# A fused decoder layer on one core: first two weight chunks split by ranges of k, products of the high parts taken ahead of the low ones

### Which function is being tuned?

```python
c_act = jax.nn.silu(c)
mod = (c_act @ w_ada[l] + b_ada[l])[:, None, :]
sh1, sc1, gt1, sh2, sc2, gt2 = jnp.split(mod, 6, axis=-1)
h = rmsnorm(x, g_norm1[l]) * (1 + sc1) + sh1
(a_q, a_kv, i_q, i_k, i_w, b_q, ...) = split_cols(h @ w_in[l], IN_SPLITS)
```

### What does the change do?

Chunks 0 and 1 are split by ranges of k (k-tiles 0 to 4, then 5 to 7) in place of whole. Two new semaphores count the high and low parts of the first range. Tiles 0 and 1 take hi x hi products first, then w_lo x h_hi, then w_hi x h_lo. `h_full` for k-tiles 0 and 1 is made on DVE. The last `w_ada` tile of part 0 is added on DVE for shift only, and multiplied directly on PE for scale. Four `keep_busy` products remain of seven. The sum of part 1 moves to the end of tile 3's four k-tiles as before, with DVE's `add_part(1)` now behind all of part 0's `h_lo` and the low parts of the first range.

```diff
-            for kt in FIRST_KTS[0]:
+            for kt in range(2, 5):
                 hidden_full(kt)
...
-            def direct(q, k):
+            def direct(q, k, gs=(0, 1), last=False):
...
-            def mod_part(q):
+            def add_up(q, g, last=True):
...
+            def hi_hi(kt):
+
+                pe.wait_ge(h_hi_made, kt + 1)
+                for t in range(2):
+                    pe.matmul(query_ps[t][:], w_hi[0][:, kt, t * P:(t + 1) * P], h_hi[:, kt, :], start=kt == 0, stop=False)
+
+            def hi_lo(kt):
+
+                for t in range(2):
+                    pe.matmul(query_ps[t][:], w_lo[0][:, kt, t * P:(t + 1) * P], h_hi[:, kt, :], start=False, stop=False)
+
+            def lo_hi(kt):
+
+                pe.wait_ge(h_ready, kt + 1)
+                for t in range(2):
+                    mm = pe.matmul(query_ps[t][:], w_hi[0][:, kt, t * P:(t + 1) * P], h_lo[:, kt, :],
+                                   start=False, stop=kt == KT - 1)
...
             pe.wait_ge(xt_read, 1)
-            keep_busy(4)
-            mod_part(0)
-            keep_busy(3)
-            chunk_ready(0)
+            keep_busy(2)
+            pe.wait_ge(ada1_added, KT - 3)
+            add_up(0, 1, last=False)
+            direct(0, KT - 1, gs=(1,), last=True)
+            pe.wait_ge(ada1_added, KT - 2)
+            add_up(0, 0).then_inc(mod1_made, 1)
+            keep_busy(2)
+            pe.wait_ge(first_hi, 1)
+            for kt in range(0, 3):
+                hi_hi(kt)
+            pe.wait_ge(first_lo, 1)
+            for kt in range(0, 3):
+                hi_lo(kt)
+            for kt in range(3, 5):
+                hi_hi(kt)
+                hi_lo(kt)
             for kt in FIRST_KTS[0]:
-                for t in range(2):
-                    query_part(t, (kt,))
+                lo_hi(kt)
             pe.wait_ge(xt_read, KT)
             direct(1, 0)
-            pe.wait_ge(first_split, 1)
+            pe.wait_ge(first_lo, 2)
             query_part(2, FIRST_KTS[0])
+            query_part(3, range(0, 4))
+            pe.wait_ge(ada1_added, 2 * KT - 3)
+            add_up(1, 0)
+            add_up(1, 1).then_inc(mod1_made, 1)
+            query_part(3, range(4, 5))
+            chunk_ready(0)
+            hi_hi(5)
+            hi_lo(5)
+            hi_hi(6)
+            hi_lo(6)
+            lo_hi(5)
+            hi_hi(7)
+            hi_lo(7)
+            lo_hi(6)
+            lo_hi(7)
             chunk_ready(1)
-            query_part(3, range(0, 4))
-            mod_part(1)
-            query_part(3, range(4, 5))
-            for kt in FIRST_KTS[1]:
-                for t in range(2):
-                    query_part(t, (kt,))
             for t in range(2, 4):
                 query_part(t, FIRST_KTS[1])
...
-            make_hi(0, None)
+            def hi_part(n, q, done):
+
+                act.wait_ge(w_loaded[n], 16)
+                k0, k1 = FIRST_KTS[q][0], FIRST_KTS[q][-1] + 1
+                act.activation(w_hi[n][:, k0:k1, :], w_raw[n][:, k0:k1, :], ACT.Copy).then_inc(done, 1)
+
+            hi_part(0, 0, first_hi)
             act.wait_ge(xt_read, KT)
             act.wait_ge(amp_ready, 1)
             for kt in FIRST_KTS[0]:
                 hidden_hi(kt)
-                if kt == 2:
-                    make_hi(1, None)
+            hi_part(1, 0, first_hi)
+            for n in range(2):
+                hi_part(n, 1, w_hi_made[n])
...
+                    gs = slice(0, 1 if (q, k) == (0, KT - 1) else 2)
+                    total = ada1_sum[q][:, gs, :]
...
             add_part(0, range(2, KT))
             amplitude(0)
-            make_lo(0)
-            hidden_lo(0, 1)
-            hidden_lo(1, 2)
-            hidden_lo(2, 3)
-            add_part(1, range(1, 2))
-            hidden_lo(3, 4)
-            hidden_lo(4, 5)
...
+            dve.wait_ge(xt_read, 2)
+            dve.wait_ge(amp_ready, 1)
+            for kt in range(2):
+                dve.tensor_scalar(h_full[kt][:], x_T[:, kt, :], amp1[:, kt:kt + 1], shift1[:, kt:kt + 1],
+                                  ALU.mult, ALU.add).then_inc(h_full_dve, 1)
+            lo_part(0, 0, first_hi, 1, first_lo)
+            for kt in FIRST_KTS[0]:
+                hidden_lo(kt)
+            lo_part(1, 0, first_hi, 2, first_lo)
+            add_part(1, range(1, 5))
+            lo_part(0, 1, w_hi_made[0], 1, w_split[0])
+            add_part(1, range(5, KT))
+            lo_part(1, 1, w_hi_made[1], 1, w_split[1])
             amplitude(1)
             for kt in FIRST_KTS[1]:
-                hidden_lo(kt, kt + 1)
+                hidden_lo(kt)
```

More of the change, by code:

```diff
@@ L877, in _ @@
             pe.wait_ge(cols_ready, 2)
-            def direct(q, k):
+            def direct(q, k, gs=(0, 1), last=False):
+                n = len(FIRST_KTS[q])
                 dst, w = (sum_ps, SUM_W) if q == 0 else (last_ps, P)
                 pe.wait_ge(ada1_in[q][k], 16)
-                for g in range(2):
-                    for m in range(len(FIRST_KTS[q])):
+                for g in gs:
+                    for m in range(n):
                         pe.matmul(dst[g][:, m, :], ada1[q][k][:, g, m * P:(m + 1) * P],
-                                  c_act[:, k:k + 1].to_broadcast([P, w]), start=k == 0 and m == 0, stop=False)
+                                  c_act[:, k:k + 1].to_broadcast([P, w]), start=k == 0 and m == 0,
+                                  stop=last and m == n - 1)
             def keep_busy(n):
@@ L904, in turn_x @@
                 mm.then_inc(xt_made, 1)
-            def mod_part(q):
+            def add_up(q, g, last=True):
                 n = len(FIRST_KTS[q])
                 dst, w = (sum_ps, SUM_W) if q == 0 else (last_ps, P)
[L910 to L915, removed]
+                for m in range(n):
+                    mm = pe.matmul(dst[g][:, m, :], ada1_sum[q][:, g, m * P:(m + 1) * P], ones[:, 0:w],
+                                   start=False, stop=last and m == n - 1)
+                return mm
             def query_part(t, kts):
@@ L1756, in add_part @@
                         dve.wait_ge(ada1_added, k - N_DIRECT[q] + (KT - 2) * q)
-                        ins = dve.scalar_tensor_tensor(out=total, in0=ada1[q][k][:], scalar=c_act[:, k:k + 1],
+                        ins = dve.scalar_tensor_tensor(out=total, in0=ada1[q][k][:, gs, :], scalar=c_act[:, k:k + 1],
                                                        in1=total, op0=ALU.mult, op1=ALU.add)
@@ L1780, in _, with lo_part @@
             amplitude(0)
-            make_lo(0)
-            hidden_lo(0, 1)
-            hidden_lo(1, 2)
-            hidden_lo(2, 3)
-            add_part(1, range(1, 2))
-            hidden_lo(3, 4)
-            hidden_lo(4, 5)
-            dve.wait_ge(w_hi_made[1], 1)
-            for m, done in ((0, first_split), (1, w_split[1])):
-                dve.tensor_tensor(w_lo[1][:, :, m * P:(m + 1) * P], w_raw[1][:, :, m * P:(m + 1) * P],
-                                  w_hi[1][:, :, m * P:(m + 1) * P].bitcast(F32), ALU.subtract).then_inc(done, 1)
-            add_part(1, range(2, KT))
+            def lo_part(n, q, made, count, done):
+                dve.wait_ge(made, count)
+                k0, k1 = FIRST_KTS[q][0], FIRST_KTS[q][-1] + 1
+                dve.tensor_tensor(w_lo[n][:, k0:k1, :], w_raw[n][:, k0:k1, :], w_hi[n][:, k0:k1, :].bitcast(F32),
+                                  ALU.subtract).then_inc(done, 1)
+            dve.wait_ge(xt_read, 2)
[11 more added lines that the diff above has]
+            lo_part(1, 1, w_hi_made[1], 1, w_split[1])
             amplitude(1)
             for kt in FIRST_KTS[1]:
-                hidden_lo(kt, kt + 1)
+                hidden_lo(kt)
             dve.wait_ge(small_in, 16 * 5)
```

13 lines of the change are left out of this document (9 added, 4 removed).

### Where does the old version spend its time?

How to read it: one execution, slowest core, us unless ns; L and a number is a source line. 1 busy time by engine, 2 the same in 40 slices (tenths; PEclk the granted TensorE clock), 3 DMA queues, 4 the chain that set the end, 5 groups by cost and what they waited for, 6 DMA issues and landing times.

```text
span 1008.5 us, 12639 instructions
## 1 busy us (share of the span) xinstructions
PE 988.0 (98%) x4897; PEld 803.9 (80%) x4897; DVE 480.3 (48%) x822; ACT 380.4 (38%) x675; POOL 100.6 (10%) x138
## 2 busy tenths in 40 slices
PE   7999999999999999999999999999999999999997
PEld 4678988878877777788888888988888888888885
DVE  4654778833235335663746464743443343331323
ACT  5254432255465666642232232442322322221222
POOL 1510000000054422200000002000000000000401
PEclk9999999999999999999999999999999999999998
DMA  8875225412230201165465652123344434232312
GB/s 327 267 232 165 84 84 146 123 45 68 80 107 22 70 25 32 33 208 188 156 198 181 220 194 84 63 84 104 104 127 151 138 104 146 84 105 84 125 43 83
DMA packets 88162, 123.11 MB, mean 122 GB/s; under 512 B 4824, under 2 KB 69941, under 8 KB 87986
## 3 DMA queue, kind: packets, MB, share of 16 engines
q1 hardware_dynamic: 87442, 115.98, 35.5%
q0 software_dynamic: 528, 6.22, 2.0%
q10 hardware_dynamic: 144, 0.26, 0.1%
HBM read 119.77 MB, written 8.45 MB: 127 GB/s over the span
## 4 chain that ended last, share of the span: by engine, by line
PE 93%; issue 2%; POOL 1%; ACT 1%; DMA 1%; DVE 1%; SPq 0%; POOLq 0%; DVEq 0%
PE tile_ps L839 19%; PE tile_ps L841 18%; PE tile_ps L840 18%; PE t_ps L1065 2%; PE s_ps L1047 2%; PE o_ps L1094 2%; PE o_ps L1246 1%; PE o_ps L1247 1%; PE tile_ps L1246 1%; PE s_ps L1246 1%; PE t_ps L1246 1%; PE o_ps L1248 1%; PE tile_ps L1247 1%; PE s_ps L1247 1%; PE t_ps L1247 1%
## 5 line engine op out<-in xcount | busy, mean ns | idle before, releaser
L839 PE MATMUL tile_ps<-h_hi,w_hi 128*128 128x512 f32 x736 | 292.6, 398 | 0.6 <-ACT z L1362 0.2
L841 PE MATMUL tile_ps<-h_hi,w_lo 128*128 128x512 f32 x736 | 287.1, 390 | 0.0
L840 PE MATMUL tile_ps<-h_lo,w_hi 128*128 128x512 f32 x736 | 286.8, 390 | 0.0
L1727 DVE TENSOR_TENSOR w_lo<-w_raw,w_hi 128x2048 fp32r<-128x2048 f32 (+3 forms) x61 | 133.4, 2187 | 163.6 <-ACT w_hi L1355 163.6
L839 PEld LDWEIGHTS tile_ps<-h_hi,w_hi 128*128 128x128 f32 x736 | 138.2, 188 | 36.9 <-issue 8.2
L841 PEld LDWEIGHTS tile_ps<-h_hi,w_lo 128*128 128x128 f32 x736 | 138.1, 188 | 29.4
L840 PEld LDWEIGHTS tile_ps<-h_lo,w_hi 128*128 128x128 f32 x736 | 138.3, 188 | 27.0 <-issue 0.2
L1355 ACT ACTIVATE w_hi<-w_raw 128x2048 fp32r<-128x2048 f32 (+3 forms) x62 | 111.1, 1792 | 48.2 <-DMA w_raw<-in_w_in_dram 11.1
L1724 DVE TENSOR_TENSOR t_lo<-t_raw,t_hi 128x2048 fp32r<-128x2048 f32 (+1 forms) x15 | 32.7, 2183 | 85.9 <-ACT t_hi L1353 85.8
L1493 ACT ACTIVATE nl<-nl,cst 128x256 f32<-128x256 f32 (+3 forms) x81 | 43.1, 532 | 49.3 <-DVE cst L1924 49.2
L1353 ACT ACTIVATE t_hi<-t_raw 128x2048 fp32r<-128x2048 f32 (+1 forms) x15 | 27.0, 1800 | 81.7 <-PE s_ps L1248 53.5
(11 more groups left out here) (385 smaller groups left out, 1670.7 us busy)
## 6 DMA issues: line engine op xcount, KB each, us to landing
w_raw<-in_w_in_dram SPq DMA_DIRECT2D x31, 1024.0 KB, 5.4
w_raw<-in_w_gate_up_dram SPq DMA_DIRECT2D x22, 1024.0 KB, 7.2
ada<-in_w_ada_dram SPq DMA_DIRECT2D x12, 1024.0 KB, 5.6
t_raw<-in_w_down_dram SPq DMA_DIRECT2D x10, 1024.0 KB, 5.1
row_copies<-row_flat POOLq DMA_DIRECT2D x1, 5632.0 KB, 21.4
ada<-in_w_ada_dram SPq DMA_DIRECT2D x8, 640.0 KB, 12.1
ada<-in_w_ada_dram SPq DMA_DIRECT2D x8, 512.0 KB, 4.5
ada<-in_w_ada_dram SPq DMA_DIRECT2D x8, 384.0 KB, 9.4
```

What stands on the lines that cost most here:

```text
L839: pe.matmul(dst[0:mw, :], wh, x_hi[:, kx, :], start=start, stop=False)
L840: pe.matmul(dst[0:mw, :], wh, x_lo[:, kx, :], start=False, stop=False)
L841: mm = pe.matmul(dst[0:mw, :], wl, x_hi[:, kx, :], start=False, stop=stop)
L1727: dve.tensor_tensor(w_lo[s][:, 0:kt, 0:n_cols], w_raw[s][:, 0:kt, 0:n_cols], w_hi[s][:, 0:kt, 0:n_cols].bitcast(F32), ALU.subtract) \
```

### What were the times without the change?

| what | value |
|---|---|
| median of three runs | 1010.43 us |
| profiled execution, its own time | 1010.29 us |
| its span, first to last instruction | 1008.5 us |
| PE busy | 988.0 us (98%) |
| DVE, ACT, POOL busy | 480.3, 380.4, 100.6 us |
| mean granted TensorE clock | 0.996 of full speed |

### What was expected?

PE, busy for 98% of the span, was taken to bound the kernel. Everything behind chunk 4 moves by 4.2 + 0.25 = 4.45: 1010.29 - 4.45 + 0.14 = 1006.0 us, range 1004.9 to 1008.0.

### Faster or slower?

Run time went down by 0.51%.

| what | before | after |
|---|---|---|
| median on the same chip, five runs each | 1011.69 us (1010.35 to 1013.46) | 1006.46 us (1005.76 to 1007.30) |
| profiled execution, its own time | 1010.29 us | 1007.30 us |
| its span | 1008.5 us | 1005.2 us |
| mean granted TensorE clock | 0.996 | 0.998 |

The ratio is 0.9949, with a 95% interval of 0.9935 to 0.9963: 3.7 to 6.6 us less. On a second occasion the same changed kernel took 1006.75 against 1010.93 us, ratio 0.9955 (0.9941 to 0.9968). It is faster, near the forecast of 1006.0 and within the range.

What follows compares the result with a forecast made beforehand.

Steps and rivals of the forecast that it cites:

- First modulation: Sums of part 0 on PE start at 24.6, and the first amplitude is ready at 28.6 instead of 29.17.
- First product: Tile 0's hi x hi starts after ACT's rounding, at 30.67 instead of 33.70: -3.03, with +0.49 for two gaps.
- The clock: Granted clock stays 1.00 through the first products, saving the 1.67 us that nine products lost at half clock.
- DVE's queue: Two new h_full cost nothing; h_lo(4) at 35.8; DVE's sums end 45.2 to 45.5, even with PE asking at 45.5.
- signs named for "wrong": 0.50 window before 40 us; PE wait on DVE's sums; copy under 4 us earlier; chunk 3 wait near 68.
- the rival in which DVE is the bound: DVE's sums of part 1 end 0.6 to 1.2 late, amplitude and copy with them: 1006.6 to 1007.2 us; 6%.
- Second amplitude, restart, tile 4: Amplitude at 47.45 (-4.2), PE restarts with k-tile 5 at 48.4 instead of 53.37, tile 4 starts at 56.7.
- The copy and chunk 4: Copy and chunk 4 move by 4.2, PE by 4.97; PE waits about 0.5 at chunk 4, everything behind moves 4.45.
- The clock fell: Rival: a 1.2 GHz stretch in the first 30 products gives back the 1.67, total 1007.7 us; 8%.
- The gain did hold downstream: Rival said otherwise: copy or chunk 4 does not move, or DVE slips, leaving 1008.4 to 1012.4 us; 9%.
- The slower rival: Chunk 3's load is caught behind the copy, PE waits 10 to 13 us at tile 6: 1016 to 1019; 4%.

Runs made afterwards that it cites:

- the tenth kernel: Changed kernel with POOL's copy issued only after chunks 4 and 5 landed, plus three small unused products before PE's first direct ones; 1006.00 us, ratio 0.9960.
- the ninth experiment: Kernel before with five instead of three unused products behind the sums of part 0; 1009.80 against 1010.33 us, ratio 0.9993.
- the seventh experiment: Changed kernel with all five h_full of part 0 made on POOL again, none on DVE; 1007.20 us, ratio 0.9963.
- the third experiment: Changed kernel without its last four unused products, both keep_busy(2) taken out; 1006.34 us, ratio 0.9965.
- the first and the fifth experiment: The first: changed kernel with POOL's copy issued only after chunks 4 and 5 landed, 1005.92 us; the fifth: changed kernel unedited, 1006.75 us.
- the fourth experiment: Changed kernel with the products of tiles 0 and 1 in the old order, new splits kept; 1008.81 us, ratio 0.9987.
- the kernel before and in the second: The second: kernel before with POOL's copy in DRAM issued only after chunks 4 and 5 landed; ratio 0.9997.

### Why was the prediction right, point by point?

**First modulation: too early by 0.7.** It put the first sums at 24.6; they began at 25.28, and the amplitude was ready at 29.23 for 28.6. The failing step is that the direct products ahead of them were taken as unchanged: they took 7.55 us for 6.51 in the profile before. One division is wrong, 2.37 / 20 being 0.119 and not 0.112, without harm: the 30 products took 3.32 us, 0.111 each.

**First product: right for another reason.** 30.67 was said, 30.29 came. The terms for ACT held (1.27 for 1280 columns, 1.28 was said), but chunk 0 landed 1.3 earlier than in the earlier trace rows, so the amplitude and not ACT's rounding came last. The working had the amplitude (28.6) 1.2 us ahead of the end of ACT's rounding (29.77). In six of the eleven profiles of the changed kernel and its variants it is the amplitude that counts, in the other five ACT's rounding, by 0.3 us or less in four of them. In the tenth kernel, where chunk 0 came at 28.83, the forecast's own order held, at 30.97.

**The clock: right in the profile, over-weighted in the time.** No window of the changed kernel fell to 0.50 ahead of its last product, and its 30 products took 7.37 for 8.47. But the 1.67 was taken from one execution of the kernel before and put in full against a median of executions of which not all lose it: by their mean clock four of 15 on the chip of the ninth experiment, seven of eleven on two others.

**DVE's queue.** The two h_full took 1.30 together and hid, but not where it was said: ACT's part was done at 28.57, ahead of them, and they moved the low part of chunk 0 to 30.56 from the 29.11 of the seventh experiment. It ended at 32.03, and PE took it at 32.18. h_lo(4) ended at 36.13 for 35.8, and DVE's sums so nearly even with PE that PE waited 0.22. That was one of the signs named for "wrong"; at a fifth of a microsecond it is the "even" of the working, not the rival in which DVE is the bound. The seventh experiment shows how close that rival was. One sum is off by 0.1 without harm: 38.0 + 1.26 and 27 products of 0.227 are 45.4.

**Second amplitude, restart, tile 4.** Said 47.45, 48.4 and 56.7; measured 47.62, 48.61 and 56.99.

**The copy and chunk 4: the mechanism right, the size off.** A wait of half a microsecond was said; 1.02 came in the first profile, none in the second. The copy was another sign for "wrong" that came true: it moved 3.60, not 4.2, as the amplitude moved 4.02 and h_lo(7) ended 4.66 after it instead of 4.22. That goes with the two h_full on DVE, as the seventh experiment shows, which has 4.21; why is open. It then took 22.0 for 21.4, so that chunk 4 gained 3.22. That is 0.98 less than the 4.2 of the sum: 0.18 from the amplitude, 0.42 from h_lo(7), 0.38 from the copy. PE took up 0.30 of slack for the 0.25 forecast, and 0.22 went after tile 8: 4.45 - 0.98 + 0.05 - 0.22 = 3.30, the measured difference of the spans.

**The total.** 1006.0 stands beside 1006.46 although the profile gained only 3.3. By the median of 1010.43 that the prediction started from, the change gained 4.0; the before of the two comparisons came out higher, at 1011.69 and 1010.93. The forecast of 4.45 lies within both intervals, and so does 4.0; the runs don't decide between them. The nearness of 1006.0 is in part luck: the profiled chain gained 1.15 less than the sum said, while the execution profiled after the change was the slowest of its five, 0.84 over their median, and the one profiled before was below all five it was timed against. What the kernel before takes goes with its mean clock: in the four comparisons that list it, 15 executions with 0.999 (13 of them on one chip) took 1009.6 us in the mean, 16 with 0.996 took 1011.0 and six with 0.995 took 1012.6, against 1006.5 for the changed kernel's eleven. So the gain is some 3 us against executions that seem to keep the clock and more against the others.

**The rivals.** The clock fell in no profile of the changed kernel ahead of its last product. Without the unused products, in the third experiment's profile, it stayed at 1.00 through transposes from 20.90 on and 1.57 us of idle. The sentence of the Trainium skill (TensorE: Matmul & The Clock Gate, Part 4) that transposes do not count as PE work in the same way is not tested by that, since other products stand ahead of the transposes and behind them. DVE as the bound is 0.2 us true, and a microsecond true once POOL makes all h_full. Beside DVE's subtractions POOL made one h_full each 1.28 us, where the first one behind the second amplitude, with DVE idle, took 0.76. The Trainium skill (Advanced Engine Details and Errata, "GPSIMD Details") has POOL share a read and a write interface with DVE, in conflict with DVE's two-input instructions; the 1.28 against 0.76 agrees. The gain did hold downstream, but for 1.2 us in one profile and 0.2 in the other. The slower rival was mispriced: chunk 3 landed after 5.1 us, 1.3 before the copy's issue, and even with that issue moved to 1.4 us behind the load it was not caught.

### What carries over to other kernels?

When an operand comes in parts, order the work by which part is ready first: high-part products ahead of the low ones took all of a wait of 2.40 us and half of one of 1.49, for some 0.5 us of gaps between the first products. After shortening a stage, look for what does not shorten with it, here a large copy that holds back the next load, and read the gain behind that event, not at the stage. And a loss seen in one profiled execution, like a clock that fell, is a loss of that execution; before entering it in a sum, see in how many of the others it stands, and on which chip.

### What the hardware did that I had not expected

**The start differs from execution to execution.** The moment at which PE's first direct products go from 6 or 7 to 11 instructions in a microsecond moves. The windows of the changed kernel:

```profile
18.00:19.00 1.00, 1.00 (x8) 1.00 (x8) 1.00 (x1) 0.00 (x0) 0.00 (x0) 1.00 1.04 394
19.00:20.00 1.00, 1.00 (x11) 1.00 (x11) 0.90 (x2) 0.00 (x0) 0.00 (x0) 1.00 1.05 399
```

and those of the kernel before, which is there nearly two microseconds sooner, with the same instructions in this stretch:

```profile
16.00:17.00 1.00, 1.00 (x7) 1.00 (x7) 0.76 (x1) 0.09 (x1) 0.00 (x0) 1.00 1.03 399
17.00:18.00 1.00, 1.00 (x11) 1.00 (x11) 0.23 (x2) 0.00 (x0) 0.00 (x0) 1.00 1.05 399
```

The clock column reads 1.00 in all four, but the trace's records of the granted clock begin only at the rise, with 1.00 from 18.7 us on in the changed kernel and from 16.9 in the kernel before; ahead of it the column's 1.00 stands for no record. The counts show the change. Over the kernels that start alike the rise came between 16.5 and 19.8 us, and the same changed kernel had 18.7 and 19.7. With it the first sums moved by up to a microsecond and a half (24.31 to 25.92 in the first and the fifth experiment), which is part of why profiles of kernels with equal medians differ by 2 us. What sets the moment was not settled; three more short products ahead, in the tenth kernel, went with the earliest rise, 15.2, in a single run.

**Nearly the same idle time kept the clock in one run and lost it in others**: 2.28 us with 1.00 behind it in the fourth experiment, 2.40 with 0.50 in the kernel before and in the second.

**A copy in DRAM held a load back only from behind.** In the changed kernel and its variants a 1 MB load took 5.0 to 5.3 us alone or just ahead of the 5.6 MB copy, and 16.8 to 21.4 when issued while the copy ran.
